# Idle products of ones in six places, interleaved sums in a half norm, and smaller closing pieces

## The diff under test

A helper writes `count` products of the matrix of ones by itself into a bank of PSUM that nothing reads there. It is called in six places of the source, of which the one ahead of the feed-forward runs in both layers: twice at the start, ahead of the feed-forward, ahead of each peer stage, and after the last half norm of peer layer 0. At the start the first weight tile is loaded before the memory tokens, which come in two halves with a wait for each. In the half norm the sums of squares are interleaved with the sums of centred values; the closing copies out of PSUM are cut in two, with the transposes waiting for each piece. In the last half norm the odd output tiles are made on VectorE, and the last transfer is cut in two.

```diff
@@ -327,6 +327,11 @@
                                                start=(k == 0), stop=(k == K - 1))
                     self.filled(ins, stage, first + j)
 
+        def keep_running(count):
+
+            for _ in range(count):
+                nc.tensor.matmul(M[2][:, 0:P], ones[:, :], ones[:, :], start=True, stop=True)
+
         def stat_pe(wait_written, signal, src, n, bank):
 
             for f in range(n):
@@ -634,8 +639,10 @@
 
                     if first:
                         sp.dma_start(xT[:, :], acts[0]).then_inc(sem("x_landed"), 16)
-                        sp.dma_start(memT[:, :], acts[1]).then_inc(sem("mem_landed"), 16)
                         sp.dma_start(ring[:, 0:KD * P], panels[0, :, 0:KD * P]).then_inc(sem("tile_landed"), 16)
+                        for i in range(2):
+                            part = slice(i * KD * T // 2, (i + 1) * KD * T // 2)
+                            sp.dma_start(memT[:, part], acts[1][:, part]).then_inc(sem(f"mem_landed{i}"), 16)
                     stream(sp, A_PANELS, A_TILES, layer * len(A_PANELS), True, others, 0 if first else AHEAD)
 
                 @block.tensor
@@ -648,11 +655,16 @@
 
                     if first:
                         pe.wait_ge(sem("ones_set"), 1)
+                        keep_running(18)
                         half_sum_pe(pe, 0)
-                        pe.wait_ge(sem("mem_landed"), 16)
-                    if first:
+                        keep_running(4)
                         pe.wait_ge(sem("tile_landed"), 16)
-                        e.feature_tiles(ring[:, 0:KD * P], "xk", 0, 1, KD, mem3, T)
+
+                        def mem_part(k):
+                            if k % (KD // 2) == 0:
+                                pe.wait_ge(sem(f"mem_landed{2 * k // KD}"), 16)
+
+                        e.feature_tiles(ring[:, 0:KD * P], "xk", 0, 1, KD, mem3, T, mem_part)
                         last_sums_pe(pe, 0)
                     w = e.panel("xk", 0)
                     if not first:
@@ -1246,8 +1259,8 @@
 
             i = TT * (TT * l + a) + j // 4
             bank = e.bank("out", i) if j % 4 == 0 else T_[e.tiles.at("out", i)[0]]
-            if j % 4 == 0:
-                e.pe.wait_ge(sem("low_closed" if j == 0 else "high_closed"), TT * l + a + 1)
+            if j % 2 == 0:
+                e.pe.wait_ge(sem("low_closed" if j < 4 else "high_closed"), 2 * (TT * l + a) + j % 4 // 2 + 1)
             ins = nc.tensor.transpose(bank[:, j % 4 * P:(j % 4 + 1) * P], ht[:, a, j * P:(j + 1) * P], ident)
             if j % 4 == 3:
                 e.filled(ins, "out", i)
@@ -1268,23 +1281,33 @@
 
         def half_sums_pe(e, l, a):
             n = TT * l + a
-            for f in range(4, KD):
-                e.pe.wait_ge(sem("half_centred"), KD * n + f + 1)
-                ins = nc.tensor.matmul(M[1][:, 0:P], ones[:, :], hxc[:, f, :], start=(f == 4), stop=(f == KD - 1))
+            bank = e.bank("squares", n)
+
+            def square(f):
+                e.pe.wait_ge(sem("half_sq"), KD * n + f + 1)
+                return nc.tensor.matmul(bank[:, 0:P], ones[:, :], hsq[:, f, :], start=(f == 0), stop=(f == KD - 1))
+
+            for f in range(KD):
+                if f >= 2:
+                    square(f - 2)
+                if f >= 4:
+                    e.pe.wait_ge(sem("half_centred"), KD * n + f + 1)
+                    ins = nc.tensor.matmul(M[1][:, 0:P], ones[:, :], hxc[:, f, :], start=(f == 4), stop=(f == KD - 1))
             ins.then_inc(sem("half_shift"), 1)
-            bank = e.bank("squares", n)
-            for f in range(KD):
-                e.pe.wait_ge(sem("half_sq"), KD * n + f + 1)
-                ins = nc.tensor.matmul(bank[:, 0:P], ones[:, :], hsq[:, f, :], start=(f == 0), stop=(f == KD - 1))
-            e.filled(ins, "squares", n)
+            square(KD - 2)
+            e.filled(square(KD - 1), "squares", n)
 
         def half_close_dve(dve, l, a):
             dve.wait_ge(sem("row_used"), (TT * l + a + 1) * PH * TOPK)
-            nc.vector.tensor_copy(ht[:, a, 0:512], M[2 * a][:, :]).then_inc(sem("low_closed"), 1)
+            for q in range(2):
+                nc.vector.tensor_copy(ht[:, a, q * 256:(q + 1) * 256], M[2 * a][:, q * 256:(q + 1) * 256]
+                                      ).then_inc(sem("low_closed"), 1)
 
         def half_close_act(act, l, a):
             act.wait_ge(sem("row_used"), (TT * l + a + 1) * PH * TOPK)
-            nc.scalar.activation(ht[:, a, 512:1024], M[2 * a + 1][:, :], ACT.Copy).then_inc(sem("high_closed"), 1)
+            for q in range(2):
+                nc.scalar.activation(ht[:, a, 512 + q * 256:512 + (q + 1) * 256], M[2 * a + 1][:, q * 256:(q + 1) * 256],
+                                     ACT.Copy).then_inc(sem("high_closed"), 1)
 
         def half_add_dve(dve, rd, l, a, f):
 
@@ -1345,11 +1368,16 @@
             for f in range(KD):
                 dve.wait_ge(sem("half_shifted"), KD * n + f + 1)
                 nc.vector.tensor_tensor(hxc[:, f, :], hxc[:, f, :], hrstd, ALU.mult).then_inc(sem("half_scaled"), 1)
+                if l and a and f % 2:
+                    dve.wait_ge(sem("half_scaled"), KD * n + f + 1)
+                    nc.vector.tensor_scalar(outh[:, a, f, :], hxc[:, f, :], vcol(vb, VEC_B, "post_g", 4 * KD + f),
+                                            vcol(vb, VEC_B, "post_b", 4 * KD + f), ALU.mult, ALU.add
+                                            ).then_inc(sem("odd_made"), 1)
 
         def half_out_act(act, l, a):
 
             n = TT * l + a
-            for f in range(KD):
+            for f in range(0, KD, 2 if l and a else 1):
                 act.wait_ge(sem("half_scaled"), KD * n + f + 1)
                 if l == 0:
                     nc.scalar.activation(hp[:, f, token_tile(a)], hxc[:, f, :], ACT.Identity,
@@ -1473,6 +1501,8 @@
                 half_turn_pe(e, rd, l, 1, j)
             half_centre_pe(pe, rd, l, 1)
             half_sums_pe(e, l, 1)
+            if l == 0:
+                keep_running(13)
 
         def peer_act(act, rd, l, second_tile, kept):
             q0, base = 16 * l, HEADS * TOPK * l
@@ -1725,12 +1755,18 @@
                         sp.wait_ge(sem("row_used"), max(rows_b.last[("far", 2 * (j % SLOTS) + h)] for h in range(2)) + 1)
 
                 stream(sp, BC_PANELS, BC_TILES, DEPTH * len(A_PANELS), False, ahead=AHEAD, ahead_of=rows_done)
-                for a in range(TT):
-                    sp.wait_ge(sem("out_made"), KD * (a + 1))
-                    sp.dma_start(out[:, a * KD * P:(a + 1) * KD * P], outh[:, a, :, :].rearrange("p f t -> p (f t)")
-                                 ).then_inc(sem(f"out_written{a}"), 16)
-                for a in range(TT):
-                    sp.wait_ge(sem(f"out_written{a}"), 16)
+                half = KD // 2
+                sp.wait_ge(sem("out_made"), KD)
+                sp.dma_start(out[:, 0:KD * P], outh[:, 0, :, :].rearrange("p f t -> p (f t)")
+                             ).then_inc(sem("out_written0"), 16)
+                for i in range(2):
+                    sp.wait_ge(sem("out_made"), KD + half * (i + 1) // 2)
+                    sp.wait_ge(sem("odd_made"), half * (i + 1) // 2)
+                    sp.dma_start(out[:, (KD + half * i) * P:(KD + half * (i + 1)) * P],
+                                 outh[:, 1, half * i:half * (i + 1), :].rearrange("p f t -> p (f t)")
+                                 ).then_inc(sem("out_written1"), 16)
+                sp.wait_ge(sem("out_written0"), 16)
+                sp.wait_ge(sem("out_written1"), 32)
 
             @block.tensor
             def _(pe):
@@ -1819,6 +1855,7 @@
                 half_sum_pe(pe, 0)
                 e.feature_tiles(w[:, KD * P:], "wo", 5, 3, KD, oxb, T)
                 last_sums_pe(pe, 0)
+                keep_running(15)
                 peer_pe(e, rd, rows_b, 0)
 
                 order = (4, 5, 6, 7, 2, 3, 0, 1)
```

## The program it belongs to

```python
def first_block(x, mem, ...):
    h = layer_norm(x, ln0_g, ln0_b)
    for l in range(DEPTH):                                   # DEPTH = 2
        mix = hybrid_mixer(h, ...)
        h = layer_norm(DEEPNORM_ALPHA * h + mix, ln1_g[l], ln1_b[l])
        xa = memory_cross_attention(h, mem, w_xq[l], w_xkv[l], w_xo[l])
        h = layer_norm(DEEPNORM_ALPHA * h + xa, ln2_g[l], ln2_b[l])
        ff = swiglu(h, w_ffn_in[l], w_ffn_out[l])
        h = layer_norm(DEEPNORM_ALPHA * h + ff, ln3_g[l], ln3_b[l])
    return h

# second block, for each of two layers i (y: latent attention, then pooling)
        x = _post_norm(x, y, g1, ln_g[i, 0], ln_b[i, 0])
        x = _post_norm(x, _peer(x * (1.0 + sc2) + sh2, *pw), g2, ln_g[i, 1], ln_b[i, 1])

def _peer(h, w_q, k1, k2, u_tab, v_tab):
    q = (h @ w_q).reshape(b, l, PEER_HEADS, 2, PEER_HALF)
    ...                                                      # scores, 16 best experts for each of 8 heads
    def one(args):
        hx, ix, gx = args
        u = jnp.take(u_tab, ix, axis=0)
        a = jax.nn.gelu(jnp.einsum('ted,td->te', u, hx), approximate=False)
        vv = jnp.take(v_tab, ix, axis=0)
        return jnp.einsum('te,ted->td', gx * a, vv)
```

## Baseline

| | before |
|---|---|
| time, median of 3 runs | 2610.54 us (2610.4 to 2611.49) |
| profiled execution, its own time | 2613.03 us |
| its span in the trace | 2611.2 us |
| mean granted TensorE clock | 0.983 of full speed |
| TensorE busy | 2300.7 us (88%) |
| VectorE busy | 1540.6 us (59%) |
| ScalarE busy | 748.1 us (29%) |
| GpSimd busy | 591.8 us (23%) |
| DMA moved | 777.45 MB, mean 298 GB/s |
| peer layer 0, gathers from, last outputs of its half norm | 1174 us to 1845 us |
| peer layer 1, gathers from, to the end | 1934 us to 2611 us |

### Its profile

The page is one execution under the profiler, slowest core; times in us unless marked ns, Lnnn a source line. Parts: engine busy times, 40 slices in busy tenths (PEclk is TensorE's granted clock), DMA queues, the critical chain, the costliest instruction groups (busy, mean ns, idle before and its releaser), DMA issues.

```text
span 2611.2 us, 24395 instructions
## 1 busy us (share of the span) xinstructions
PE 2300.7 (88%) x8188; PEld 1494.4 (57%) x8188; DVE 1540.6 (59%) x3753; ACT 748.1 (29%) x2150; POOL 591.8 (23%) x529
## 2 busy tenths in 40 slices
PE   8999999999999999998988778777989988777776
PEld 7678888876888888574543223322765533233322
DVE  3744642264545314356777777875376777677774
ACT  2322100122220003333333333433233333233333
POOL 0000000000000000004445354452024443544442
PEclk9999999999999999999999999999989999999999
DMA  7314586442428854119999999999559999999996
GB/s 300 129 68 190 202 328 262 175 150 97 181 108 314 314 194 158 69 65 410 419 421 420 417 418 415 406 421 401 226 204 421 420 421 421 418 414 415 403 421 273
DMA packets 92461, 777.45 MB, mean 298 GB/s; under 512 B 10288, under 2 KB 11440, under 8 KB 12080
## 3 DMA queue, kind: packets, MB, share of 16 engines
q0 software_dynamic: 73728, 536.90, 49.8%
q1 hardware_dynamic: 18608, 238.99, 23.9%
HBM read 774.80 MB, written 1.05 MB: 297 GB/s over the span
## 4 chain that ended last, share of the span: by engine, by line
DMA 26%; PE 17%; POOL 7%; DVE 5%; issue 5%; ACT 2%; POOLq 0%; another core or an unknown queue 0%; ACTq 0%
DMA weight_ring<-tables,arena 17%; DMA arena<-tables,arena 9%; PE misc L1467 6%; POOL arena L1637 5%; PE tile L302 3%; POOL weight_ring L1637 3%; PE tile L315 2%; PE tile L1376 1%; DVE weight_ring L1609 1%; DVE arena L1609 1%; PE tile L1421 1%; PE misc L1799 1%; PE tile L325 1%; PE tile L1776 0%; PE tile L1777 0%
## 5 line engine op out<-in xcount | busy, mean ns | idle before, releaser
L1467 PE MATMUL misc<-arena 128*128 128x512 f32 x1216 | 581.7, 615 | 147.0 <-ACT arena L1560 117.0
L1637 POOL DMA_INDIRECT arena<-tables,arena x304 | 354.2, 1165 | 807.2 <-DVE arena L1228 422.0
L1609 DVE CUSTOM_DVE_ANT_0 arena<-arena,memT 128x1024 f32<-128x1024 f32 x304 | 371.5, 1225 | 221.2 <-DMA arena<-tables,arena 190.7
L1467 PE MATMUL misc<-weight_ring,arena 128*128 128x512 f32 x832 | 392.6, 610 | 103.6 <-ACT arena L1560 86.8
L1467 PEld LDWEIGHTS misc<-arena 128*128 128x128 f32 x1216 | 225.5, 194 | 438.0 <-issue 246.3
L302 PE MATMUL tile<-xT,weight_ring 128*128 128x256 f32 x1792 | 388.6, 379 | 0.0
L302 PEld LDWEIGHTS tile<-xT,weight_ring 128*128 128x128 f32 x1792 | 340.3, 190 | 47.9 <-issue 1.8
L1467 PEld LDWEIGHTS misc<-weight_ring,arena 128*128 128x128 f32 x832 | 151.1, 192 | 318.8 <-issue 168.8
L1609 DVE CUSTOM_DVE_ANT_0 weight_ring<-weight_ring,memT 128x1024 f32<-128x1024 f32 x208 | 254.2, 1224 | 119.7 <-DMA weight_ring<-tables,arena 104.6
L1546 ACT ACTIVATE arena<-arena 128x2 f32<-128x2 f32 x258 | 52.5, 203 | 803.1 <-DVE arena L1609 683.8
L1637 POOL DMA_INDIRECT weight_ring<-tables,arena x208 | 232.0, 1115 | 111.3 <-issue 55.6
(11 more groups left out here) (289 smaller groups left out, 2344.5 us busy)
## 6 DMA issues: line engine op xcount, KB each, us to landing
weight_ring<-panels SPq DMA_DIRECT2D x109, 2048.0 KB, 7.8
arena<-tables,arena POOLq DMA_INDIRECT x304
weight_ring<-tables,arena POOLq DMA_INDIRECT x208
arena<-c_rows SPq DMA_DIRECT2D x2, 1024.0 KB, 22.3
weight_ring<-panels SPq DMA_DIRECT2D x1, 1536.0 KB, 11.1
cst<-consts SPq DMA_DIRECT2D x1, 1224.0 KB, 26.3
xT<-acts SPq DMA_DIRECT2D x1, 1024.0 KB, 4.9
memT<-acts SPq DMA_DIRECT2D x1, 1024.0 KB, 7.0
```

What stands on the lines that cost most here:

```text
L1467: ins = nc.tensor.matmul(M[2 * a + b][:, :], diag[:, s % NDIAG, :], slot(rows, s)[:, D + b * 512:D + (b + 1) * 512], start=first_row, stop ...
L1609: nc.vector.tensor_tensor_reduce(out=u, in0=u, in1=ht[:, n // PH, :], scale=1.0, scalar=0.0, op0=ALU.mult, op1=ALU.add, accum_out=dot[:, c ...
L1637: pool.indirect_dma_start(slot(rows, s), None, tables, bass.IndirectOffsetOnAxis(idx[:, n % 2, k:k + 1], 0)).then_inc(landing(rows, s), 16)
```

## A guess before measuring

Where the change acts, TensorE was taken to set the end, running at a lower granted clock after waits. Gains of 5.2 + 4.7 + 1.8 + 2.0 + 2.3 + 0.5 + 1.0 = 17.5 us gave 2593 us, range 2587 to 2601.

## Timing with the edit

About level: a run takes 0.48% less time than it did.

| | before | after |
|---|---|---|
| time, median of 5 runs | 2610.54 us (2608.89 to 2612.46) | 2598.05 us (2595.51 to 2601.41) |
| ratio | | 0.9952, 95% interval 0.994 to 0.9964 |
| profiled execution, its own time | 2613.03 us | 2601.41 us |
| its span | 2611.2 us | 2599.5 us |
| mean granted TensorE clock | 0.983 | 0.986 |

The change makes the kernel 12.5 us faster (2610.54 less 2598.05), 0.48%. The profiled execution after is the slowest of its five.

The account below looks back on a forecast made before the run.

Parts of the forecast that it names:

- The way to a slower end: Clock falls in gaps despite products; at 0.44 us each, five groups overrun by 2 to 3.5 us; near 2620 us; slower: 0.02.
- The two feed-forwards: Gap of 4.38 us ahead of each feed-forward: 18 idle products give back 2.6 us per layer, 5.2 us in all.
- the two peer starts: First peer query tiles: slow stretches of 1.9 + 3.2 us; gathers behind should shift by nearly all, 4.7 us.
- behind peer layer 0: After the first peer layer: low clock loses 3.1 us; 13 products at half clock overrun the gap, so 1.8 us.
- The start: First loads: 16 records that took 6.31 us could begin about 1 us earlier; norm chain caps the gain at 2.0 us.
- The interleaved squares: Two exposed norms: removes VectorE's 0.99 us wait for squares, a little more in the slower norm; 2.3 us.
- The closing halves and the outputs: Closing in halves 0.5 us; outputs on two engines (3.18 us of ScalarE to about 2.6) and shorter last transfer 1.0 us.

## Afterwards

### Why the prediction was right in direction and 5 us too high in the gain

The forecast was 2593 us, a gain of 17.5 us, and the measured one is 2598.05 us, 12.5 us.

**The main cause of the gain is the one it named.** TensorE had waited 3.3 to 4.4 us at these norms and then ran the first part of its next weights at half clock. Products of ones in these gaps hold the clock: 64 records of the feed-forward took 14.05 us after the change and 16.54 before. Without any product the changed kernel took 2608.02 us, so the products are worth 8 to 10 us of the gain (the changed kernel took 2598.05 us at first and 2599.97 us beside this run). The way to a slower end that the forecast named, products that run at 0.44 us each and overrun the gaps, did not come: behind the norms 18 took 4.18 us, 0.23 each. The Trainium skill, "TensorE: Matmul & The Clock Gate", section "What's actually happening", says that the default state is throttled and that activity releases it. By that rule products in a gap hold the clock, and the trace agrees, with a granted clock of 1.00 from 260 to 280 us after, where it was 0.83 before.

**The two feed-forwards (forecast 5.2 us).** Right: with these products alone the kernel took 2606.06 us, 5.0 us less than the 2611.09 us of the kernel before beside it, and in its profile the two gaps gave 5.3 us.

**The peer layers (forecast 4.7 us for the two peer starts and 1.8 behind peer layer 0).** The sum came out, a little low: with the products of the peer layers alone the kernel took 2604.41 us, 7.1 us less than before. One step of it was wrong. The forecast had the 13 products after the half norm of peer layer 0 run partly at half clock and overrun their gap. They took 3.07 us, full clock, and the panel behind them 14.05 us where it had taken 17.05. The low clock that the old profile showed just ahead of them was a matter of that one execution: a second profile of the kernel before has 10.96 us in place of 12.58 for the norm, and 15.74 us for the panel. At the peer starts 32 records take 3.81 us at full clock and not 3.5, so the first profile had 1.6 + 2.9 us to give there and not 1.9 + 3.2.

**The start (forecast 2.0 us).** Near: the first gated projection began 1.9 us earlier in the two traces. Some of that is the draw: in the four profiles of kernels with the old start it began at 27.08 to 28.14 us, in the two of the changed kernel at 25.90 and 25.92. With the new order of loads but no products it began at 26.49 us, so the products gave 0.6 us of it. The 16 records of the first tile took 3.69 us and not 6.31, but the 18 products ahead of them took 6.11 us, where 18 took 4.18 elsewhere. That this is the clock is read from these lengths alone, since the windows give 1.00 for the whole start of both kernels.

**The interleaved squares (forecast 2.3 us): a step that failed.** It took the 0.99 us that VectorE waited for the squares as won. In the last norm, from the first centring to the reciprocal, 5.50 us became 5.37, so 0.1 us were won, and as little (0.12 us) in the norm of peer layer 0, read against a profile with the old order. The squares no longer end late, but the centred sums now alternate with them on TensorE, and the next step needs those. Of before, the timeline of ScalarE:

```profile
2600.47 0.28 ACT L1317 ACTIVATE arena<-misc 128x128 f32<-128x128 f32 x1 [0.30 <-PE misc L1273]
```

and of after, ScalarE and VectorE:

```profile
2590.25 0.28 ACT L1340 ACTIVATE arena<-misc 128x128 f32<-128x128 f32 x1 [1.26 <-PE misc L1295]
2590.56 0.49 DVE L1346 SCALAR_TENSOR_TENSOR arena<-misc,arena 128x128 f32<-128x128 f32 x2 [1.92 <-ACT arena L1340]
2590.97 0.28 DVE L1352 SCALAR_TENSOR_TENSOR arena<-tile,arena 128x128 f32<-128x128 f32 x1
```

ScalarE waits 1.26 us for the shift sum instead of 0.30, and the row of the squares on VectorE has no wait any more: the wait of 0.99 us moved one step ahead in the same chain. With the old order put back, the time did not change (2599.34 us beside 2599.97). This is the largest miss in the sum, some 2 us.

**The closing halves and the outputs (forecast 0.5 + 1.0 us).** The first was right and the second too high: the stretch from the close to the first centring went from 3.58 to 3.37 us, 0.2 in each of two norms, and that from the reciprocal of the last norm to the end of the span from 7.55 to 7.15 us, 0.4 us. The outputs on two engines took 2.89 us from the first to the last, where ScalarE alone had 3.18 and the forecast 2.6, and the shorter last transfer gave 0.1 us, where 0.4 were left for it.

**What was not in the sum.** The forecast priced only the gaps that were slow in its profile. The two layer boundaries, each with 2.3 to 2.8 us of idle time, had run at full clock there and were left out. In the profile after they ran at half clock for some six microseconds and cost 3.04 and 2.92 us: without them the two profiles would be 17.7 us apart, where the forecast's sum is 17.5. That these agree so well is luck: the panel behind peer layer 0 gave 3.0 us for a forecast of 1.8, and of the 2.3 us that the two norms gave in these traces 1.6 were the low clock inside one norm of that one old profile, while interleaving and closing gave 0.7 for a forecast of 2.8. The medians show the shortfall too. The products of the feed-forwards alone, those of the peer layers alone, and all the rest of the change alone gained 5.0, 7.1 and 3.1 us, together 15.2, and the whole change 12.5 (11.1 in the runs beside them). So some 3 us are missing only when the parts are put together, as far as the spread of the runs lets this be told. That it is the boundaries that take them is not shown.

In ten profiles the first boundary lost 0, 1.6 to 1.7, or 3.0 us, and the second 0, 1.7 or 2.9. Both were at full clock in the two profiles of the kernel before. In the eight profiles of kernels with some part of the change, only one of sixteen boundaries was, and that one in the changed kernel with 2.8 us of useless products ahead of it. Filled gaps ahead are not needed for such a loss: the kernel with none filled at all lost 1.7 us at each. Nor are other instructions ahead needed: the kernel with the products of the peer layers alone has those of the kernel before up to 1150 us, and lost 1.7 us at each. The same page of the Trainium skill, same section, says that the monitor of the clock runs freely and "doesn't reset when your kernel starts"; by that rule a gap of this length loses more or less by the moment at which it comes, and the trace agrees as far as that the three sizes occur at the same two places. What the runs leave open is what decides the size of the loss. Two profiles of the changed kernel agreed here, and so did two of the kernel before. Moving all work by 2.8 and 5.2 us changed the losses in the profile but left the medians 2.1 and 4.9 us higher, as if nothing were gained on average. Nor was it shown how often each size occurs in executions that were not profiled; the times of the changed kernel spread over 6.1 us, as much as both boundaries together lost.

### What to carry to other kernels

Where TensorE waits a few microseconds for a norm and its next work is then slow at a granted clock of 0.5, harmless products in the gap, a little shorter than the gap, give back nearly all of the slow stretch: here 1.6 to 3.0 us for each of five gaps of 3.3 to 4.4 us, between the two profiles. One profile is one draw: price a gap by several profiles, and count gaps that happened to be at full clock as ones that can turn slow. An engine's wait that is removed inside a chain of statistics is only worth what the next step of the chain no longer waits for. And gains of this kind may not add up: by the medians the parts gained 15.2 us one by one and 12.5 together.

### What the runs showed of the hardware

- The loss behind a short gap came in steps, not in all sizes: at the two boundaries 0, about 1.7 and about 3.0 us in ten profiles, for idle times of 2.31 to 2.78 us that hardly differed. Behind the gaps of 4.38 us ahead of the feed-forwards it was 1.7 to 3.0 us in eight places, with sizes in between.
- A gap of 3.33 us can leave no trace at all: with the feed-forward products alone the panel behind it took 14.05 us, where it took 15.74 and 17.05 us in two profiles of the kernel before.
- Two profiles of the changed kernel agreed within 0.04 us from 13 to 1171 us, slow stretches included, while its times spread over 6 us. Two profiles of the kernel before were 0.3 to 0.6 us apart in that part.
